# Moving transfers of an S5 and attention layer to another queue, putting two evictions earlier, and splitting small matmuls over the array

### What does this kernel compute?

```python
def _mixer_inputs(x, norm_gain, w_in, q_gain, k_gain):
    h = _rmsnorm(x, norm_gain) @ w_in                  # 2048 -> 8448
    u, z_a, q, k, v, z_b, g_a, g_b = jnp.split(h, SPLITS, axis=-1)
    q = _rmsnorm(q.reshape(B, L, 16, 64), q_gain); k = _rmsnorm(k.reshape(B, L, 2, 64), k_gain)

def _s5(u, h0, lam, bb, c, d_skip):                    # 64 groups x 16 channels, 64 complex states
    bu = einsum('blgc,gpc->blgp', u, bb)
    h[t] = lam * h[t-1] + bu[t]                        # along the sequence
    y = Re(einsum('blgp,gcp->blgc', h, c)) + d_skip * u

def _band_attention(q, k, v, rel_table, sinks):        # chunks of 64, keys of chunks c-2, c-1, c
    s = einsum('bnqhgd,bnshd->bnhgqs', qb, kb) * SCALE + _rel_bias(rel, rel_table)
    s = where(key_chunk >= 0, s, -inf)
    o = einsum('bnhgqs,bnshd->bnqhgd', _sink_softmax(s, sinks), vb)

def _merge(x, y_ssm, z_a, o, z_b, g_a, g_b, ...):
    g = gelu(y_ssm)
    br_a = g * sigmoid(g @ w_glu + b_glu) * silu(z_a);  br_b = o * silu(z_b)
    return x + (sigmoid(g_a) * (br_a @ w_out_a) + sigmoid(g_b) * (br_b @ w_out_b)) @ w_o
```

### What was edited?

The four stores of the powers (`store_c`) and the loads of U and B (the first two blocks) go from ScalarE's queue to SyncE's, put at fixed places in the stream of weight loads: `store_c(i)` behind the load of unit 8, 11, 13 and 16, U in two halves ahead of units 18 and 19, B behind unit 19. The eviction of unit 2 goes ahead of the parameter chain and the eviction of unit 30 ahead of the scan's tail; the weights of unit 4 are rounded ahead of the parameter chain's first Exp. The S5 matrix K (`ssm_mats`) is computed with four 32-column groups side by side in one PSUM bank, and so copied and stored as 128 partitions instead of 32. The scores take the heads in two halves on rows 0 to 63 and 64 to 127, with K loaded twice, in place of 65 rows with a mask row; the first two chunks write the mask with a memset. The first two turns of the loop over gates are written out on VectorE.

```diff
                 spe.wait_ge(w_split, n - 1)
                 load(n, p)
 
-            spe.wait_ge(prep, 5)
+            spe.wait_ge(prep, 2)
             for kv in range(2):
-                spe.dma_start(k_scr[kv, 0:HD, 0:PAD], zeros[0:HD, :]).then_inc(pads_stored, 16)
-                spe.dma_start(k_scr[kv, HD:HD + 1, :], mask_row[:]).then_inc(pads_stored, 16)
+                spe.dma_start(k_scr[kv, :, 0:PAD], zeros[0:HD, :]).then_inc(pads_stored, 16)
             spe.dma_start(v_scr[0:PAD, :], zeros[:]).then_inc(pads_stored, 16)
             for p in range(2):
                 next_unit(4 + p, p)
             spe.wait_ge(rel_copied, 1)
             spe.dma_start(f_scr, fsb[:].unsqueeze(1).broadcast_to([16, QC, RELW])).then_inc(f_stored, 16)
 
-            with spe.Fori(3, U_G // 2 + 1) as i:
-                for p in range(2):
-                    next_unit(2 * i + p, p)
-            spe.wait_ge(blk_stored, 48 * 4)
+            def store_c(i):
+
+                spe.wait_ge(mats_ready, i + 1)
+                for r in range(2):
+                    for g2 in range(2):
+                        spe.dma_start(c_scr[r].rearrange("p (j a) n -> a p j n", a=2)[g2][:, ds(BLK * i, BLK)],
+                                      powers[64 * g2:64 * g2 + 64, :, 0, r, CH:(STEP + 1) * CH]).then_inc(c_stored, 16)
+
+            def load_u(s):
+                spe.dma_start(U[16 * (7 - s):16 * (8 - s)],
+                              u_scr.rearrange("t (g c) (s k) -> s c (t g) k", g=8, s=STEP)[s]).then_inc(u_loaded, 16)
+
+            for n in range(6, 18):
+                next_unit(n, n % 2)
+                if n in C_AT:
+                    store_c(C_AT.index(n))
+            spe.wait_ge(blk_stored, 32 * 4)
             spe.wait_ge(c_stored, 64 * 4)
             for p in range(2):
                 spe.wait_ge(u_stored[p], 64)
+            for p in range(2):
+                for s in range(4 * p, 4 * p + 4):
+                    load_u(s)
+                next_unit(18 + p, p)
+            for b in range(2):
+                spe.dma_start(Bst[b][:], b_scr[:, BLK * b:BLK * b + BLK]).then_inc(bst_loaded[b], 16)
+            with spe.Fori(10, U_G // 2 + 1) as i:
+                for p in range(2):
+                    next_unit(2 * i + p, p)
             with spe.Fori(0, 7) as c:
                 for k in range(4):
                     next_unit(U_G + 2 + 4 * c + k, k % 2)
...
             pe.wait_ge(small_loaded, SMALL * 16)
             nc.tensor.matmul(ps[0:16, 6, 0:RELW], tab[:], hot[:], start=True, stop=True).then_inc(rel_ready, 1)
             pe.wait_ge(ssum_done, 1)
-            pe.wait_ge(prep, 5)
+            pe.wait_ge(prep, 2)
             sum_squares(ssum, 4, ones).then_inc(ss_ready, 1)
 
             def ssm_mats(i):
                 pe.wait_ge(mats_ready, i + 1)
-                for j in range(BLK):
+                for jj in range(2):
                     for ri in range(2):
-                        last = nc.tensor.matmul(ps[0:32, 4 + j // 4, (j % 4) * P:(j % 4 + 1) * P],
-                                                bdiag[:, j, ri, :], powers[:, j, 0, ri, 0:P],
-                                                start=(ri == 0), stop=(ri == 1))
+                        for q in range(4):
+                            j = 4 * jj + q
+                            last = nc.tensor.matmul(ps[32 * q:32 * q + 32, 4, jj * P:(jj + 1) * P],
+                                                    bdiag[:, j, ri, :], powers[:, j, 0, ri, 0:P],
+                                                    start=(ri == 0), stop=(ri == 1))
                 last.then_inc(kk_ready, 1)
                 for half in range(2):
                     if half:
...
                 last.then_inc(y_done, 1)
 
             def scores(c, kv):
-                pe.wait_ge(qk_loaded, 64 * c + 32 * kv + 32)
-                for j in range(4):
-                    last = nc.tensor.matmul(ps[:, 4 + j // 2, (j % 2) * BAND:(j % 2 + 1) * BAND],
-                                            Qp[:, 2 * j:2 * j + 2, :].rearrange("p a q -> p (a q)"), Kb[:],
-                                            start=True, stop=True)
+                pe.wait_ge(qk_loaded, 128 * c + 64 * kv + 64)
+                for j in range(2):
+                    for r in range(2):
+                        rows = slice(HD * r, HD * r + HD)
+                        last = nc.tensor.matmul(ps[:, 4 + r, j * BAND:(j + 1) * BAND],
+                                                Qp[rows, 2 * j:2 * j + 2, :].rearrange("p a q -> p (a q)"), Kb[rows],
+                                                start=True, stop=True)
                 last.then_inc(scored, 1)
 
             def turn():
...
             act.wait_ge(rel_ready, 1)
             A(fsb[:], ps[0:16, 6, 0:RELW], ACT.Copy).then_inc(rel_copied, 1)
 
-            def store_u(n, p, i):
-                hi(n + 2, p, i + 1)
+            def store_u(n, p, i, split=True):
+                if split:
+                    hi(n + 2, p, i + 1)
                 act.wait_ge(acc_free, n + 1)
                 act.dma_start(u_scr[ds(n, 1)].rearrange("a p n -> (a p) n"), Eb[p][:]).then_inc(u_stored[p], 16)
 
-            def store_c(i):
-
-                act.wait_ge(mats_ready, i + 1)
-                for r in range(2):
-                    for g2 in range(2):
-                        act.dma_start(c_scr[r].rearrange("p (j a) n -> a p j n", a=2)[g2][:, ds(BLK * i, BLK)],
-                                      powers[64 * g2:64 * g2 + 64, :, 0, r, CH:(STEP + 1) * CH]).then_inc(c_stored, 16)
-
             def kk_evac(i):
 
                 if i:
-                    act.wait_ge(blk_stored, 48 * i)
+                    act.wait_ge(blk_stored, 32 * i)
                 act.wait_ge(kk_ready, i + 1)
-                A(kk[:], ps[0:32, 4:6, :].rearrange("p b (j n) -> p (b j) n", j=4), ACT.Copy).then_inc(kk_copied, 1)
+                A(kk[:], ps[:, 4, 0:2 * P].rearrange("p (j n) -> p j n", j=2), ACT.Copy).then_inc(kk_copied, 1)
 
             def bt_evac(i):
...
             A(sp["sn"][:], sp["rs"][:], ACT.Sin).then_inc(par_act, 1)
             A(sp["cs"][:], sp["rc"][:], ACT.Sin).then_inc(par_act, 1)
 
-            for p in range(2):
-                store_u(2 + p, p, 1)
+            store_u(2, 0, 1, False)
+            store_u(3, 1, 1)
             for i in range(2, 4):
                 store_u(2 * i, 0, i)
-                store_c(i - 2)
                 store_u(2 * i + 1, 1, i)
                 kk_evac(i - 2)
                 bt_evac(i - 2)
...
 
             finish_q(0)
 
-            act.wait_ge(blk_stored, 48 * 4)
-            act.wait_ge(c_stored, 64 * 4)
-            for p in range(2):
-                act.wait_ge(u_stored[p], 64)
-            for s in range(STEP):
-                load(U[16 * (7 - s):16 * (8 - s)], u_scr.rearrange("t (g c) (s k) -> s c (t g) k", g=8, s=STEP)[s], u_loaded)
-            for b in range(2):
-                load(Bst[b][:], b_scr[:, BLK * b:BLK * b + BLK], bst_loaded[b])
             squares_q(1)
             with act.Fori(2, 4) as i:
                 finish_q(i - 1)
...
             gate_z(1, 1)
 
             def load_qk(c, kv):
-                load(Qp[0:HD], q_scr[8 * kv:8 * kv + 8, :, ds(QC * c, QC)].rearrange("h d n -> d h n"), qk_loaded)
-                load(Kb[:], k_scr[kv, :, ds(QC * c, BAND)], qk_loaded)
+                for r in range(2):
+                    rows = slice(HD * r, HD * r + HD)
+                    h = 8 * kv + 4 * r
+                    load(Qp[rows], q_scr[h:h + 4, :, ds(QC * c, QC)].rearrange("h d n -> d h n"), qk_loaded)
+                    load(Kb[rows], k_scr[kv, :, ds(QC * c, BAND)], qk_loaded)
 
             act.wait_ge(m_zeroed, 1)
             load_y(act.dma_start, 0)
...
 
             def skip_term(i):
 
-                tt(dI[:], diag[:].unsqueeze(1).broadcast_to([32, BLK, CH]), dsk[:, ds(BLK * i, BLK)].unsqueeze(2).to_broadcast([32, BLK, CH]), ALU.mult)
+                tt(dI[:], diag[:].unsqueeze(1).broadcast_to([P, 2, CH]), dsk[:, 2 * i:2 * i + 2].unsqueeze(2).to_broadcast([P, 2, CH]),
+                   ALU.mult)
                 dve.wait_ge(kk_copied, i + 1)
                 st.wait()
                 v.tensor_tensor(kk[:, :, 0:CH], kk[:, :, 0:CH], dI[:], ALU.add).then_inc(kk_sum, 1)
...
             for p in range(2):
                 dve.wait_ge(acc_free, p + 1)
                 scale_u(p, halves(u_raw[p][:])).then_inc(u_first, 1)
-
+            evac_u(2, 0, 1)
 
             dve.wait_ge(par_act, 1)
             tt(s["ang"], s["aim"], s["dt"], ALU.mult)
...
                 dve.wait_ge(bt_ready, 2 * i)
                 dve.wait_ge(c_stored, 64 * i)
 
-            for p in range(2):
-                evac_u(2 + p, p, 1)
+            evac_u(3, 1, 1)
             for i in range(2, 4):
                 if i > 2:
                     block_free(i - 2)
...
                 for k in range(8, 16):
                     chunk_step(16 * i + k, hcol(16 * i + k), hcol(16 * i + k + 1))
```

(64 more changed lines are left out.)

### What did one profiled run look like?

The page is one execution under the profiler, slowest core; times in us unless marked ns, Lnnn a source line. Parts: engine busy times, 40 slices in busy tenths (PEclk is TensorE's granted clock), DMA queues, the critical chain, the costliest instruction groups (busy, mean ns, idle before and its releaser), DMA issues.

```text
span 1657.8 us, 26281 instructions
## 1 busy us (share of the span) xinstructions
PE 1595.0 (96%) x10543; PEld 1522.8 (92%) x10543; DVE 684.0 (41%) x1043; ACT 463.0 (28%) x560; POOL 492.4 (30%) x120
## 2 busy tenths in 40 slices
PE   7899986999999799999999999999999999999999
PEld 7899975999999799999999999998999999988887
DVE  8788874771588513213132232324841111520000
ACT  7311221221111133424434244335421111311110
POOL 4322212222333232322323223221533333333332
PEclk9999997999999899999999999999999999999999
DMA  7544339233422344354443554454433333324430
GB/s 259 137 130 138 117 120 144 107 108 125 128 97 92 104 134 119 106 147 114 140 119 106 143 115 135 127 154 144 149 125 124 123 123 123 105 95 140 140 140 32
DMA packets 163412, 208.40 MB, mean 126 GB/s; under 512 B 106482, under 2 KB 123682, under 8 KB 149668
## 3 DMA queue, kind: packets, MB, share of 16 engines
q1 hardware_dynamic: 46740, 125.00, 23.4%
q10 hardware_dynamic: 116624, 82.71, 18.6%
HBM read 162.27 MB, written 42.77 MB: 124 GB/s over the span
## 4 chain that ended last, share of the span: by engine, by line
PE 78%; DVE 13%; issue 4%; ACTq 2%; ACT 1%; DVEq 0%; DMA 0%; SPq 0%
PE ps L438 57%; PE ps L696 13%; DVE rc L1174 3%; DVE pt L1174 2%; DVE H L1174 2%; PE ps L596 1%; ACTq L739 1%; PE ps L610 1%; DVE sq L1182 1%; PE ps L590 1%; DVE sq L1174 1%; PE ps L589 1%; DVE ssum L1165 1%; PE ps L460 1%; DVE powers L1239 1%
## 5 line engine op out<-in xcount | busy, mean ns | idle before, releaser
L405 POOL TENSOR_TENSOR w_lo<-raw,w_hi 128x2048 fp32r<-128x2048 f32 (+1 forms) x111 | 490.4, 4419 | 1140.7 <-ACT w_hi L736 1140.7
L438 PE MATMUL ps<-x_hi,w_hi 128*128 128x320 f32 x2112 | 491.7, 314 | 33.8 <-DVE E L1357 17.8
L438 PE MATMUL ps<-x_lo,w_hi 128*128 128x320 f32 x2112 | 484.7, 311 | 0.0
L438 PE MATMUL ps<-x_hi,w_lo 128*128 128x320 f32 x2112 | 484.1, 311 | 0.0
L736 ACT ACTIVATE w_hi<-raw 128x2048 fp32r<-128x2048 f32 (+1 forms) x111 | 196.7, 1775 | 771.5 <-PE ps L438 414.9
L438 PEld LDWEIGHTS ps<-x_hi,w_hi 128*128 128x128 f32 x2112 | 356.1, 190 | 39.2 <-DVE E L1357 18.8
L438 PEld LDWEIGHTS ps<-x_lo,w_hi 128*128 128x128 f32 x2112 | 356.3, 189 | 0.0
L438 PEld LDWEIGHTS ps<-x_hi,w_lo 128*128 128x128 f32 x2112 | 356.2, 189 | 0.0
L1357 DVE TENSOR_TENSOR E<-ps,rinv 128x640 f32<-128x640 f32 x58 | 47.6, 824 | 343.9 <-PE ps L438 329.2
L736 ACT ACT_TABLE_LOAD x76 | 97.5, 1283 | 115.2 <-issue 89.4
L696 PE MATMUL ps<-w_hi,mix_hi 128*128 128x512 f32 x320 | 124.6, 389 | 0.0
(11 more groups left out here) (200 smaller groups left out, 1704.1 us busy)
## 6 DMA issues: line engine op xcount, KB each, us to landing
raw<-in_wts SPq DMA_DIRECT2D x99, 1024.0 KB, 4.9
g_scr<-E ACTq DMA_DIRECT2D x32, 320.0 KB, 2.2
E<-g_scr ACTq DMA_DIRECT2D x32, 320.0 KB, 3.1
x_raw<-in_xT SPq DMA_DIRECT2D x16, 320.0 KB, 8.0
z_scr<-E ACTq DMA_DIRECT2D x16, 320.0 KB, 2.2
Y<-in_x_tok ACTq DMA_DIRECT2D x20, 256.0 KB, 4.7
out_y_tok<-Y ACTq DMA_DIRECT2D x20, 256.0 KB, 2.6
c_scr<-powers ACTq DMA_DIRECT2D x16, 256.0 KB, 4.0
```

The source lines that it names most:

```text
L405: return nc.gpsimd.tensor_tensor(w_lo[p][:, cols], raw[p][:, cols], w_hi[p][:, cols].bitcast(F32), ALU.subtract)
L438: last = nc.tensor.matmul(outs[:, h, :], w[p][:, c:c + P], act[k][:, h * HALF:(h + 1) * HALF], start=(k == 0 and w is w_hi and act is hi), ...
```

### How fast was the old version?

| what | us |
|---|---|
| median of 3 runs | 1660.41 (1659.61 to 1661.41) |
| the profiled execution | 1659.57, span 1657.8 |
| TensorE matmuls busy | 1595.0 (96%) |
| VectorE busy | 684.0 (41%) |
| ScalarE busy | 463.0 (28%) |
| GpSimd busy | 492.4 (30%) |
| mean granted TensorE clock | 0.986 of full speed |

### What happened to the run time?

The kernel now needs 0.62% less time.

The changed kernel takes 1650.46 us (1647.85 to 1653.26, 5 runs) against 1660.41 us before: a ratio of 0.9938, 95% interval 0.9922 to 0.9954, some 10 us faster. The forecast was 1632 us, with a range from 1612 to 1650, so the median lies just above the range. The profiled span went from 1657.8 to 1648.6 us.

What follows compares the result with a forecast made beforehand. TensorE (96% busy) was taken to bound the kernel, so only its waits, the lower clock behind them and the small matmuls could be won. The terms 4 + 17 + 8 + 5 - 6 = 28 us gave 1632 us, range 1612 to 1650.

Steps and rivals of the forecast that it cites:

- the scan's tail: VectorE's scan end, 557.4 to the eviction at 563.8 us: of TensorE's 7.8 us wait 6 go, plus 2 us of clock.
- the scores: Attention scores, 1.34 us 16 times: two halves side by side could save up to 10 us, counted as 5.
- the S5 blocks: S5 blocks, 3.63 us four times: counted as 0, since VectorE's powers limit there.
- the late stores: Third block's powers stored behind unit 13's load, landing near 198 us; VectorE's last block some 8 us later: 6 us lost.
- the slower case: Stores and U loads hold back VectorE and SyncE's weight stream, eating all gains: 1668 us; chance of slower 0.04.
- The loads of U: ScalarE's 16.9 us issue delays squares, TensorE waits 14.9 us; on SyncE this goes, with about 2 us clock: 17 us.
- The first eviction: Unit 2's eviction behind the parameter chain costs 5.9 us; with 3.4 us behind the power stores, 4 us net won.

### Why was the prediction wrong?

**The main cause.** The forecast said that the change would win 28 us; it won 10. Two of the four stores of the S5 powers were put behind weight loads that could not yet be issued, so they left SyncE at 150 and 196 us, 9 and 13 us after VectorE had finished those powers. VectorE may not overwrite the powers until they are stored, stood still for 9.62 and 18.71 us, and made TensorE wait 8.70 us ahead of the third S5 block and 11.57 us ahead of the fourth. With these two stores one place earlier in the same queue, and nothing else touched, the kernel took 1630.63 us instead of 1650.46: the place cost 19.8 us. Of the 9.2 us between the profiled spans, 3.9 were won up to the product V (the S5 inputs), where the forecast had 15; 0.6 from there to the first attention scores, where it had 8; and 4.8 among the scores, where it had 5. That the kernel with the stores in time comes out next to the forecast of 1632 us is luck: the scan's tail still gave nothing there, and the stage of the S5 blocks gave more than was counted.

**The step that failed first: the size of the loss by the late stores.** The prediction saw the mechanism and counted 6 us lost, from a store landing near 198 us and a fourth block starting 8 us late (by its own landing it would have been 10). The issue came about as its terms gave (188.8 + 1.9 + 4.7 is 195.4), from 196.06 us, but VectorE went on only at 204.63, and the fourth block began 16.8 us later than before (187.82). The forecast allowed about 3 us from issue to landing; this took 8.6 us. The profile before had four of these stores issued in some 3.6 us and one landing 4.0 us after its issue, so nearly 7 us by an estimate from these two. The sum also left out that the store before it was late in the same way (only the slower case that it named had that: the moved stores and loads hold back both VectorE and the weight stream, for 1668 us, where its own terms, 48 us of losses against 34 of gains, give 1674): the third block began 4.1 us later than before (159.32 against 155.25), while TensorE, faster by then, arrived earlier. TensorE's granted clock also fell in these holes, to a mean of 0.87 and 0.84 at 190 to 262 us against 0.95 and 0.96; behind a wait of 8.70 us the S5 block's 32 matmuls ran at a granted clock of 0.50 (1.2 GHz) and took 1.94 us, behind one of 0.57 us at 1.00 (2.4 GHz) and took 1.08 us. Counted 6 us, the late stores cost 19.8.

**The step that was wrong: the scan's tail.** The prediction counted 6 us and 2 us of clock for putting the eviction of unit 30 (a unit is one block of weights) ahead of the tail of VectorE's scan. The eviction did come earlier and TensorE's wait for it fell from 7.8 to 1.29 us, yet between the product V and the first scores only 0.6 us were won (241.2 us before, 240.6 after). The next limit was left out: ScalarE rounds the weights of unit 34 only after it has waited for the end of the scan, loaded Q, K and the bias, and waited for the stored states to land. So TensorE, now early, waited 4.97 us at 588 us for GpSimd's low part, and the clock in 580 to 600 us had a mean of 0.83. With that rounding moved ahead of the loads of Q, K and the bias, the kernel took 1641.67 us, 8.8 us less than with the change (7.4 us at the first scores), which is what the tail had been counted for.

**The loads of U.** Counted 17 us, which was the whole wait of 14.9 and 2 us of clock; alone on the kernel before they gave 12.5 us, since a wait of 2.4 us was left and the clock still fell behind it. The mechanism was right. Of the slower case, the half that had the stores hold back VectorE came true for two of the three later blocks; the other half, that the loads of U would hold back SyncE's weight stream, did not.

**The first eviction and the S5 blocks.** The earlier eviction of unit 2 was counted as 4 us net, and the blocks as 0, since VectorE's building of the powers would limit there. At the first block nothing was won: TensorE's wait of 5.9 us for the eviction went, a wait of 7.72 us for the powers came, and the block started at 108.03 instead of 107.72 us. What was won behind it shows only when ScalarE is free of the stores. V starts at 359.8 us with the loads of U and B alone moved, at 358.5 with all of the change but the stores, and at 345.3 with the stores on SyncE in time as well: 1.3 us for all the rest, 13.2 more for the stores. ScalarE issues four stores for 3.57 to 4.14 us ahead of its copy of each K, and TensorE waits for these copies 4.1 us before the change, 11.5 with the stores on ScalarE and the shorter blocks, and 1.3 with the stores on SyncE in time. So ScalarE's copies, not only VectorE's powers, limited this stage. In the changed kernel the late stores hid this gain. How much of it needs the column groups, which make the blocks shorter, was not run.

**What came as counted.** From the first scores to the last, 503.3 us before and 498.5 after, so 4.8 us for the 5 counted for the scores; with the loads of U and B alone moved it was 503.3 again. The change touches more in this stretch (the mask, the two turns written out), and no run has the scores alone.

### What carries over to other kernels?

A transfer moved to another engine's queue inherits every wait that stands ahead of it in that program: place it by when its data are ready and by who waits for its landing, not by where the queue looks idle. After taking away one wait, look for the next input that TensorE needs there (here rounded weights in a third engine's program), or the gain is given back two units later.

### What did the runs show that was not expected?

Four groups of 32 columns side by side ran the same 32 matmuls in 1.08 us instead of 3.68 in the timelines, both at a granted clock of 1.00 (2.4 GHz), 3.4 times as fast. The Trainium skill, "TensorEngine Tiling (Array Packing)", section "Theoretical Speedup", gives up to 4 times for a small dimension of 32; the trace agrees. The two row halves of the scores gave less: 0.92 us for 8 instructions in the timeline instead of 1.51, 1.6 times. In time it was less again: from their start to that of the product behind them 0.85 us (607.97 to 608.82) instead of 1.21 (612.51 to 613.72).

Issuing four stores can take as long as one of them takes to land. Four stores of 256 KB keep the issuing engine's queue for 3.3 to 4.4 us after the change, about 1 us each, while one lands in 4.0 us (median, before) to 6.3 us (after). The Trainium skill, "DMA: Bandwidth & Descriptors", section "Issuing engines are not separate DMA queues", says that issuing from several engines saves only the sequencer's time, usually small relative to the DMA itself. For one store that holds here, about 1 us against 4.0; but four stood ahead of ScalarE's copies, and taking them off its queue was worth 11.5 us in the right place (1642.14 us with the stores on ScalarE, 1630.63 on SyncE).
